# Two weight quarters of each Strassen pair in PSUM for VectorE, two plain pairs at the head, and the third weight in pieces of 8, 8 and 6 K tiles

**Profiler page.** One profiled execution on the slowest core, in us unless ns is written; L12 is line 12 of the kernel. 1 busy time (PEld: TensorE's weight loads), 2 busy tenths in 40 slices (PEclk: granted clock), 3 DMA queues, 4 the chain that ended last, 5 costly groups with the idle time before them and its releaser, 6 DMA issues.

```text
span 2895.2 us, 55288 instructions
## 1 busy us (share of the span) xinstructions
PE 2726.0 (94%) x22788; PEld 2377.6 (82%) x22788; DVE 1795.3 (62%) x2038; ACT 1256.5 (43%) x1691; POOL 1286.8 (44%) x529
## 2 busy tenths in 40 slices
PE   7999999998999999989899997999999998999996
PEld 6778877888889887778888986898978787789895
DVE  5766555337667654546766767584853563859485
ACT  6576663334333344533433334342435552434243
POOL 3354444125455424351545544454623361446462
PEclk9999999999999999999999998999999999899998
DMA  5122122223231222001223121323213201132330
GB/s 199 45 81 74 44 103 73 102 88 127 93 115 61 88 97 88 31 32 59 111 93 115 61 88 61 117 88 117 109 38 106 79 2 48 71 117 88 117 116 31
DMA packets 34605, 244.09 MB, mean 84 GB/s; under 512 B 3856, under 2 KB 3904, under 8 KB 6208
## 3 DMA queue, kind: packets, MB, share of 16 engines
q1 hardware_dynamic: 32544, 232.88, 21.8%
q0 software_dynamic: 1824, 7.93, 0.8%
HBM read 238.63 MB, written 2.16 MB: 83 GB/s over the span
## 4 chain that ended last, share of the span: by engine, by line
PE 45%; issue 26%; POOL 22%; DVE 5%; ACT 1%; POOLq 0%; DMA 0%; DVEq 0%; SPq 0%; ACTq 0%
POOL wl L2401 16%; PE ps L2924 7%; PE ps L3014 6%; PE ps L2163 6%; PE ps L2106 5%; POOL hl L2396 3%; PE ps L2155 3%; PE ps L3004 2%; PE ps L2969 2%; PE ps L3187 2%; PE ps L3138 2%; PE ps L2256 1%; PE ps L2241 1%; PE ps L2227 1%; POOL wl L1705 1%
## 5 line engine op out<-in xcount | busy, mean ns | idle before, releaser
L1705 POOL TENSOR_TENSOR wl<-raw,wh 128x2048 fp32r<-128x2048 f32 x60 | 274.9, 4582 | 521.3 <-ACT wh L2458 463.3
L2401 POOL TENSOR_TENSOR wl<-raw,wh 128x1024 fp32r<-128x1024 f32 (+1 forms) x108 | 311.3, 2884 | 331.8 <-ACT wh L2479 331.8
L2401 POOL TENSOR_TENSOR wl<-rawf,wh 128x1024 fp32r<-128x1024 f32 (+1 forms) x112 | 298.3, 2665 | 216.4 <-ACT wh L2479 216.4
L3004 PE MATMUL ps<-xh,wh 128*128 128x256 f32 x1280 | 368.0, 287 | 14.3 <-DVE sum L2679 7.0
L3004 PE MATMUL ps<-xl,wh 128*128 128x256 f32 x1280 | 363.9, 284 | 0.0
L3004 PE MATMUL ps<-xh,wl 128*128 128x256 f32 x1280 | 363.5, 284 | 0.0
L3004 PE MATMUL ps<-th,wh 128*128 128x256 f32 x960 | 284.6, 296 | 64.8 <-DVE sum L2679 44.6
L2479 ACT ACTIVATE wh<-rawf 128x1024 fp32r<-128x1024 f32 (+1 forms) x168 | 172.1, 1036 | 352.3 <-DVE rawf L2658 175.1
L2479 ACT ACTIVATE wh<-raw 128x1024 fp32r<-128x1024 f32 (+1 forms) x168 | 172.8, 1035 | 317.6 <-DVE raw L2658 157.1
L3004 PE MATMUL ps<-th,wl 128*128 128x256 f32 x960 | 282.2, 294 | 0.0
L3004 PE MATMUL ps<-tl,wh 128*128 128x256 f32 x960 | 282.1, 294 | 0.0
(11 more groups left out here) (447 smaller groups left out, 6907.4 us busy)
## 6 DMA issues: line engine op xcount, KB each, us to landing
raw<-stream SPq DMA_DIRECT2D x152, 1024.0 KB, 4.8
rawf<-stream SPq DMA_DIRECT2D x64, 1024.0 KB, 4.8
btw<-bias_rows POOLq DMA_DIRECT2D x2, 1536.0 KB, 9.1
x<-x_in SPq DMA_DIRECT2D x4, 512.0 KB, 5.9
x<-x_in POOLq DMA_DIRECT2D x2, 1024.0 KB, 8.4
out<-x SPq DMA_DIRECT2D x4, 512.0 KB, 2.6
sgp<-sg POOLq DMA_DIRECT2D x2, 640.0 KB, 4.2
cst<-consts SPq DMA_DIRECT2D x1, 1108.0 KB, 11.1
```

The costliest lines, as they stand in the source:

```text
L1705: nc.gpsimd.tensor_tensor(wl[:, p, :], raw[:, p, :], wh[:, p, :].bitcast(F32), ALU.subtract).then_inc(s["chunk_lo"], 1)
L2401: gp.tensor_tensor(quad_part(q, True)[:, c], quad_source(q)[:, c], quad_part(q, False)[:, c].bitcast(F32), ALU.subtract).then_inc(s["quad_ ...
L3004: mm = te.matmul(ps[:, bank, 256 * m:256 * m + 256], quad_part(q, low)[:, c], r[:, k, :], start=(fresh and m + k + n == 0), stop=(m == 1 a ...
```

**Starting point.**

- median of 3 runs: 2901.19 us (lowest 2899.22)
- the profiled execution: its own time: 2896.88 us
- its span: 2895.2 us
- mean granted TensorE clock: 0.974
- busy: PE / PEld: 94% / 82% of the span
- busy: DVE / ACT / POOL: 62% / 43% / 44%
- the four FFN stages, first matmul to first matmul of the stage that follows: 386.9, 390.1, 402.2 us; the last ends the program

**Reference program.**

```python
def swiglu_half(x, w1, w3, w2):
    return 0.5 * ((jax.nn.silu(x @ w1) * (x @ w3)) @ w2)

def second_block(x, ...):
    for l in range(DEPTH_2):          # 2
        x = layer_norm(ALPHA * x + swiglu_half(x, ffn1_w1[l], ffn1_w3[l], ffn1_w2[l]), ...)
        ...                            # mixer
        x = layer_norm(ALPHA * x + swiglu_half(x, ffn2_w1[l], ffn2_w3[l], ffn2_w2[l]), ...)
```

**Modification.**

- Pair 1 is computed as pair 0 is, with 96 matmuls of 512 columns (`chunk_t`), so that pair 2 is the first Strassen pair (`FIRST_PAIR`). T1 to T3's parts are made while pair 1 runs.
- From pair 3 on, ScalarE copies A11 and A22 as they were loaded into PSUM (`copied`, 128x1024, banks 0, 1 and 2, 3). VectorE reads them there for S3, S1, S2 and S4; S2 is written to PSUM over A11. VectorE's lo parts are now those of A11, S2 and A22, all read from PSUM; GpSimd makes those of A12, S3, S1, S4, and all of the down pieces.
- The products keep to three banks, 4, 5 and 6. Silu writes its results into PSUM, from where `gated` reads them.
- The pieces are pairs 0 to 3, 4 to 7 and 8 to 10: 8, 8 and 6 K tiles.
- GpSimd waits for the sixth sum of squares before the two lo parts of the next stage (`next_rests`).
- ScalarE's wait for the layer's parameters stands behind the first FFN instead of ahead of it.

The diff, cut to its core:

```diff
-PIECES = ((0, 1, 2), (3, 4, 5, 6), (7, 8, 9, 10))
-LAST_PAIR = 10
+PIECES = ((0, 1, 2, 3), (4, 5, 6, 7), (8, 9, 10))
+FIRST_PAIR, LAST_PAIR = 2, 10
...
-        return "dve" if n in (S2, S3, S4) else "pool"
-    return "dve" if (n % 2 if m < 2 else n == 1) else "pool"
+    return "dve" if kind == "pair" and n in (A11, S2, A22) else "pool"
...
+        def psum_quad(b):
+            return ps[:, 2 * b:2 * b + 2, :].rearrange("p a b -> p (a b)")
...
+            if m > FIRST_PAIR and (n == S2 or of_low and n in (A11, A22)):
+                return psum_quad(n == A22)
...
+            def next_rests(l, w, off):
+                pool.wait_ge(s["ln_square_sum"], sq_no(l, w) + 6)
                 for p in range(2):
                     rest(pool, c_no(l, off) + p, p)
...
+                def copied(i, b):
+                    act.wait_ge(*ffn_landed(l, w, FFN_STREAM.index(("pair", i, b))))
+                    if i == FIRST_PAIR + 1:
+                        act.wait_ge(evac[1], n_evac(l, 1, off) + 2)
+                    if b == 0:
+                        act.wait_ge(*quad_summed(l, w, i - 1, S4))
+                        act.wait_ge(*low_ready(l, w, PAIR_AT[i - 1] + S2))
+                    else:
+                        act.wait_ge(*low_ready(l, w, PAIR_AT[i - 1] + A22))
+                    ac.activation(psum_quad(b), pair_half(i, b, b), ACT.Copy).then_inc(s["quad_copy"], 1)
...
-                        ac.activation(silu_t[:, :, 0:256], ps[:, bank_of(i), :].rearrange("p (a b) -> p a b", a=2), ACT.Silu).then_inc(s["product_act"], 1)
+                        ac.activation(ps[:, BANK_A, :], ps[:, BANK_A, :], ACT.Silu).then_inc(s["product_act"], 1)
...
+                    if kind == "pair" and not last and n in (A11, S2):
+                        copied(m + 1, int(n == S2))
+                    if kind == "down" and m < 2 and n in (1, 2):
+                        copied(PIECES[m + 1][0], n - 1)
...
-                act.wait_ge(s["layer_params_in"], l * 16 + 16)
                 ffn(l, 0)
+                act.wait_ge(s["layer_params_in"], l * 16 + 16)
...
-                    a, b = pair_half(i, 0, 0), pair_half(i, 0, 1)
-                    c, d = pair_half(i, 1, 0), pair_half(i, 1, 1)
+                    own = i > FIRST_PAIR
+                    a, d = (psum_quad(0), psum_quad(1)) if own else (pair_half(i, 0, 0), pair_half(i, 1, 1))
+                    b, c = pair_half(i, 0, 1), pair_half(i, 1, 0)
...
+                for p in range(2):
+
+                    pe.wait_ge(evac[p], n_evac(l, p, off) + 1)
+                    chunk_t(l, off, 2 + p, p)
```

More of the change, by code:

```diff
@@ L331 @@
     "quad_hi": "ScalarE has rounded a quadrant of a pair of chunks, or of a sum of such, or a tile's weights of a down stage, or a sum of x's quadrants",
-    "quad_lo_dve": "the lo part of one of these that VectorE makes, T1 and T2 first",
-    "quad_lo_pool": "and of one that GpSimd makes, T4 second, T3 fourth",
+    "quad_lo_dve": "the lo part of one of these that VectorE makes, T1 and T2 first, T3 fifth",
+    "quad_lo_pool": "and of one that GpSimd makes, T4 first",
+    "quad_copy": "A11, then A22 of a pair in PSUM",
     "quad_used": "TensorE is through with a quadrant's product, or with a tile of a down stage",
-    "quad_sum": "sums of a pair's quadrants: S3, S1, S2, S4; those of x's, T1, T2, T4, T3, stand behind pair 1's S1",
+    "quad_sum": "sums of x's quadrants, T1, T2, T4, T3; then of the pairs' quadrants: S3, S1, S2, S4",
     "product_act": "ScalarE's steps of a pair: the first product in SBUF, silu of C11, then of C12",
@@ L359 @@
     "ln_scaled": "a tile times gain / std",
-    "ln_x": "ScalarE has written a tile of x",
+    "ln_x": "ScalarE has written a tile of x, 8 at first for those of the first block",
     "ln_hi": "its hi part",
@@ L698, in chunk_landed @@
                 return loads(l, 0, 27)
-            return loads(l, 0, 0 if off < OFF_IN else 9 + (off - OFF_IN) // 2 if off < OFF_UP2 else 18)
+            return loads(l, 0, off // 2 if off < OFF_IN else 9 + (off - OFF_IN) // 2 if off < OFF_UP2 else 18 + (off - OFF_UP2) // 2)
         def ffn_landed(l, w, at):
@@ L2336, in used_up @@
                 kind, m, b = FFN_STREAM[at]
-                if at < 2:
+                if at < 4:
                     sp.wait_ge(s["chunk_lo"], c_no(l, (OFF_UP1, OFF_UP2)[w]) + at + 1)
                 elif kind == "down":
[L2340 to L2344, removed]
-                else:
-                    sp.wait_ge(*low_ready(l, w, PAIR_AT[m] + A12))
-                    sp.wait_ge(*low_ready(l, w, PAIR_AT[m] + S4))
+                    for d in (2 * b, 2 * b + 1):
+                        sp.wait_ge(*low_ready(l, w, PIECE_AT[m] + d))
+                else:
+                    for o in (S1, A22) if b else (A11, S2, S4):
+                        sp.wait_ge(*low_ready(l, w, PAIR_AT[m] + o))
             def ffn_loads(l, w, n):
@@ L2979, in product @@
                 q = PAIR_AT[i] + o
-                if o == A11 and i == 2:
-                    pe.wait_ge(evac[0], n_evac(l, 0, (OFF_UP1, OFF_UP2)[w]) + 1)
-                    pe.wait_ge(evac[1], n_evac(l, 1, (OFF_UP1, OFF_UP2)[w]) + 1)
-                if o == A11 and i > 2:
-                    pe.wait_ge(*pair_acted(l, w, i - 2, 3))
+                first_of = [m for m in range(1, 3) if i == PIECES[m][0]]
+                if o == A11 and i > FIRST_PAIR:
+                    pe.wait_ge(*pair_step(l, w, i - 1, HIDDEN0))
+                    if first_of:
+                        pe.wait_ge(*piece_added(l, w, first_of[0] - 1, 6))
+                if o == S1 and i > FIRST_PAIR:
+                    pe.wait_ge(*pair_step(l, w, i - 1, HIDDEN1))
                 if o == A12:
@@ L2988, in product @@
                     pe.wait_ge(*pair_step(l, w, i, {S3: U2, A22: U3, S4: C22}[o]))
-                if i == 1 and o in (S1, S2, A22, S3):
+                if i == FIRST_PAIR and o in (S1, S2, A22, S3):
                     pe.wait_ge(*x_low_ready(l, w, (S1, S2, A22, S3).index(o)))
@@ L2997, in product @@
                     rh, rl = T_HI[t], T_LO[t]
-                bank = bank_of(i) + {A11: 0, A12: 0, S2: 1, S3: 1, A22: 1, S1: 2, S4: 2}[o]
+                bank = {A11: BANK_A, A12: BANK_A, S2: BANK_C, S3: BANK_C, A22: BANK_C, S1: BANK_E, S4: BANK_E}[o]
                 fresh = o in (A11, S2, S1)
@@ L3010, in down_part @@
                 q = PIECE_AT[m] + d
-                bank = (3, 4 if m < 2 else 5)[d % 2]
+                bank = down_bank(m, d)
                 for a, k in enumerate(ks):
```

249 lines of the change are left out of this document (133 added, 116 removed).

**After the run.** Run time went down by 4.6%.

The change took 2766.17 us, median of 4 runs (2759.94 to 2769.82), against 2900.2 before on the same chip: a ratio of 0.9538, 95% interval 0.9516 to 0.9561. One of the four runs of before took 7146.6 us, and the ratio leaves it out. The forecast was 2778, the range 2761 to 2832. The profiled execution took 2766.3 us, with a span of 2764.2.

The account below looks back on a forecast made before the run. TensorE, busy 94%, was taken as the bound, its waits mostly due to VectorE slowed beside GpSimd. Removed 140.3 less new 16.9 gives 123.4; 2896.88 becomes 2773.5, plus 4.3 to the median: 2778 us, range 2761 to 2832.

Parts of the forecast that it names:

- start: First matmul of pair 0 to A11 of pair 2, four stages: 61.0 us removed, 1.5 new in the third stage.
- middle: A11 of pair 2 to A11 of pair 10, four stages: 54.1 us removed, 4.0 new at pair 2.
- end: Stage ends: wait of 3.8 us and 2.5 lost behind it, 25.2 removed over four; 2.2 and 6.0 new.
- hand-offs that I couldn't see: Unseen new waits between engines, 0.8 us a stage, a chosen figure: 3.2 us in all.
- a PSUM operand does not free VectorE: Rival: VectorE's long subtractions stay held up beside GpSimd; 2832 us, or 2870 with waits in 24 pairs; chance 0.06.
- So a wait of 1.8 us costs 3.85 us: Strassen pair taking 24.01 us instead of 20.16: TensorE's 1.8 us wait plus the low granted clock behind it.
- Pair 2: Pair still reading SBUF: lo of A22 beside two GpSimd subtractions, third add 0.8 to 1 us late; 4.0 us over four stages.
- The last piece: Shortened to 6 K tiles: 2.2 us waiting for hidden lo parts, 6.0 for VectorE's chain at the end, over four stages.
- The `sqa` edit: GpSimd's wait at stage ends puts its 4.5 us subtraction behind VectorE's add, removing 6.3 us a stage, 25.2 in all.
- The copies and the slack: ScalarE's copies into PSUM at 1.06 us each; VectorE's third add ends 1.8 us before TensorE needs it.
- The rival of late copies: Two added copies per pair make ScalarE's chain late: price 48 us over 24 pairs, 2826 us; chance 0.09.
- The signs of being wrong: Copies into PSUM over 1.9 us; TensorE waiting on the third add from pair 4; new stage-end wait over 3 us.

Follow-up runs that it names:

- e1: Changed kernel, copies into PSUM kept, but VectorE reads A11 and A22 and keeps S2 in SBUF: 2793.07 us, ratio 0.9649.
- e10: As e1, with ScalarE's silu results for the gates in SBUF too: 2832.32 us, ratio 0.977.
- e9: Changed kernel with each ScalarE copy into PSUM cut into 16 copies of 64 columns: 2781.9 us, one run.
- e5b: Changed kernel with the old pieces of 6, 8, 8 K tiles, beside the change on one chip: 2760.61 us against 2770.24.
- e3: Changed kernel without GpSimd's wait for the sixth sum of squares: 2790.99 us, ratio 0.9631.
- e4: Kernel before, with only GpSimd's wait for the sixth sum of squares added: 2876.75 us, one run.
- e6: Changed kernel with one more ScalarE copy, into SBUF, ahead of each copy into PSUM: 2772.2 us, one run.
- e7: Kernel before, with only ScalarE's wait for the layer's parameters moved behind the FFN: 2891.09 us, one run.
- e8: As e1, with the two copies into PSUM left out too: 2798.14 us, one run.

**Why the prediction was right, and where it was off.**

Its own sum against the traces, each over four stages:

| term | forecast | measured |
|---|---|---|
| start: 61.0 removed, 1.5 new | 59.5 | 247.43 - 187.94 = 59.5 |
| middle: 54.1 removed, 4.0 new (pair 2) | 50.1 | 54.0 |
| end: 25.2 removed, 2.2 + 6.0 new | 17.0 | 15.5 |
| hand-offs that I couldn't see | -3.2 | none found |
| outside the FFN stages | 0 | 2.0 |
| between the profiled executions | 123.4 | 131.0 in the span, 130.6 in the time |
| profiled execution to median | +4.3 | -0.1 |

The 54.0 are 1004.20 + 4 x 10.886 - 993.76, where 10.886 us are the two K tiles (48 x 0.2268). The prediction's 950.1 is 949.9 without its rounding; it changes nothing. For the end, from A11 of pair 10 on, the traces of before and after give 236.64 and 193.55 + 3 x 10.9 over three stages, and 95.4 and 79.4 + 10.9 in the last.

- **What bounds the kernel: held.** TensorE's waits were all that there was to win, and VectorE beside GpSimd was their cause. e1 and e10 show both halves of it; "a PSUM operand does not free VectorE" (2832) is refuted. e10, at 2832, lands on that rival's time, but partly by luck: the rival added 54 to a forecast that was 12 too high, and e10 lies 62 to 66 above the change, 58.1 of them in the middle, 4.9 at the last piece and the rest not followed up.
- **The reading of the middle was too narrow.** I spoke of the sums and lo parts alone, with the gates among "everything else". By e1 and e10, with the quarters taken away first, the gates' operand is worth as much as the quarters': 29.6 and 28.5 us. The trace of before had it: its 80 gates take 1.78 us on average, over two and a half times what they take with the change. The sum was not hurt, since it compared stretches and not instructions. The row of before (count | busy, mean ns):

```profile
L2684 DVE TENSOR_TENSOR hf<-hf,sg_t 128x512 f32<-128x512 f32 x80 | 142.6, 1783 | 8.6 <-ACT sg_t L2504 3.7
```

- **"So a wait of 1.8 us costs 3.85 us"** was right for that pair and not a rule. In the first stage before, the pairs 4, 5, 8 and 9 took 24.0, 24.0, 22.5 and 22.7 us against 20.16, with granted clocks of 0.93, 0.93, 1.00 and 1.00; in e9 a pair lost 0.3 us in all. The sum didn't rest on it, only the prices of rivals, which were too high for it. The 1.7 us of clock that those prices use has no row of its own either: 3.85 less 1.8 is 2.05.
- **Pair 2: 4.0 forecast, 0.3 came.** I had its lo part of A22 held up by two subtractions of GpSimd. VectorE began it at 697.23, GpSimd its own at 697.38, so VectorE's took 1.29 us and GpSimd's 3.42. Which of the two began first was not forecast; 0.15 us decided it, and that part is luck.
- **The last piece: 8.2 forecast for both waits (about 2 a stage); e5b gives 3.6 in the second stage, some 14 if the others are alike.** The place was right and the wait short (0.64), but behind it the clock is 0.77. The end as a whole still missed by only 1.5, since more was removed than my 6.3 a stage: with the old pieces the second stage's end is 6.8 us shorter than before (78.36 to 71.54). Two errors that partly cancel; that too is luck.
- **The `sqa` edit: 25.2 forecast;** 25 by e3 and 20 by e4 (one run). It holds with the rest of the change and, mostly, without it.
- **The copies and the slack: held.** 1.02 us a copy (I took 1.06), a slack of 2.1 (1.8), both found again in e6 and e9. The rival of late copies (2826) needs 2.1 us of ScalarE more per pair, which isn't there; and its price was too high, since e9, with 2.8 more, lost 9.9 us in the middle and not 48.
- **The signs of being wrong** did not come: the copies took 1.02 us (the mark was 1.9), TensorE waited for no third add from pair 4 on, and the new wait at a stage's end was 0.64 us (the mark was 3).
- **Third start:** the wait for the parameters was worth 4.1 us and not all of the difference (e7).

Of the 11.8 us between forecast and median, 4.4 come from adding before's distance of its median to its profiled execution, which after did not have; 7.2 from the terms (7.6 in the span): 3.9 too much left in the middle, 3.2 for hand-offs chosen without a row and 2.0 outside the stages, against 1.5 too much gain at the end; 0.2 are rounding. The best kernel found is the change with the old pieces.

**What to carry to other kernels.**

When two engines slow each other, ask of every instruction of the late one what its operands are, the small ones too: here, once the long sums were held up again, the 512-element gates were worth as much as they, and moving one operand of each to PSUM, with copies by an engine that had room, removed every wait of the middle. Price a remaining wait with the slow stretch behind it, in matmuls per microsecond, and not by its own length. When a change bundles several edits, run them apart: one of these (8, 8, 6) costs 10 us and hid behind the 140 that the others gave.

**What the runs showed of the hardware.**

- A VectorE step with two SBUF operands and a GpSimd step slow each other, and the one that begins first is served first. In pair 2 of the first stage, 0.15 us decided:

```profile
697.23 1.29 DVE L2701 TENSOR_TENSOR wl<-rawf,wh 128x1024 fp32r<-128x1024 f32 x1
...
697.38 3.42 POOL L2410 TENSOR_TENSOR hl<-hf,hh 128x1024 fp32r<-128x1024 f32 x1
```

- With one operand in PSUM neither is held up: over all of the change the 96 lo parts `wl<-ps,wh` take 1.218 us on average, and GpSimd's `wl` steps of 1024 elements 2.405 us (from `raw`) and 2.452 (from `rawf`) instead of 2.910 and 2.728 before. The Trainium skill (SBUF — State Buffer, section Who interferes with whom) has VectorE's second pair of SBUF ports shared with GpSimd under an exclusive lock; by that rule, of VectorE's sums, lo parts and gates exactly those with two SBUF operands contend with GpSimd's steps, and e1, e10 and these rows agree.
- Reading or writing PSUM costs VectorE nothing visible at this size: 1.213 to 1.226 us for the sums, against 1.22 in SBUF beside an idle GpSimd.
- A copy of 64 columns costs ScalarE 0.15 us in a row of 15 (2.26 us), so that cutting a copy of 1024 columns into 16 makes 2.4 us of 1.02.
- Two executions of the same changed kernel had spans of 2764.2 and 2770.4 us, with the middle equal to 0.01 us in each stage. What differs lies elsewhere: 5.6 us between the first matmuls of the third and the fourth stage, 1.6 in the last end. So differences of 5 us in single runs (e8) prove nothing.
